# Delta-rule temporaries moved to other buffers, own weight units requested at other points, and five small changes, in a two-block transformer kernel

### Which function is being tuned?

```python
# first block
h = rmsnorm(x, ln_g);  proj = h @ w_in          # cut into gMLP, delta rule, cross attention
out_a = gmlp_spatial_gating(g_u, g_v, ws, bs, ln_g, ln_b) * silu(g_z)
q, k, v = split(causal_conv_silu(concat(d_q, d_k, d_v), conv_w))
o = gated_delta_rule(l2norm(q) * 128**-0.5, l2norm(k), v, g, sigmoid(d_b))
    # by chunk: T = inverse(I + strict(kb k^T * decay)); value = T vb; k_cumdecay = T (kb e^g)
    # v_new = value - k_cumdecay S; o = q_g S + attn v_new; S = S e^g_last + k_dec^T v_new
out_b = rmsnorm(o, dn_g) * silu(d_z)
out_c = softmax(cq mk^T * 128**-0.5) mv * silu(c_z)   # mk, mv = rmsnorm(mem) @ w_mem_kv
x = rmsnorm(x + concat(out_a, out_b, out_c) @ w_out, final_g)
# second block
h = rmsnorm(x, norm_mix_gain);  q_a, k_a, v_a, q_b, k_b, v_b, f, g_a, g_b = split(h @ w_in_2)
o_a = stick_breaking_attention(q_a, k_a, v_a);  o_b = forgetting_attention(q_b, k_b, v_b, log_sigmoid(f + b))
x = x + (sigmoid(g_a) * (o_a @ w_branch_a) + sigmoid(g_b) * (o_b @ w_branch_b)) @ w_out_2
h = rmsnorm(x, norm_ffn_gain);  q = h @ w_query       # 8 heads, two halves of 128
s1, i1 = top_k(q_first . sub_keys);  s2, i2 = top_k(q_second . sub_keys)   # 16 each
gates, ids = softmax(top_k of s1 + s2), i1 * 128 + i2                      # 16 experts a head
x = x + sum_k gates_k * gelu(expert_u[ids_k] . h) * expert_v[ids_k]
out = rmsnorm(x, norm_final_gain)
```

### What was edited?

`xt` and `vb` move from the region A to the lower part of the second half of the `wlo` region, `st`, `vn0` and `kcd` to parts of `xlo` and `xhi`; the order of the slots in the rings is changed to suit, and own units 2 to 6 are requested at other signals. GpSimd begins to lower w_out only after the first `ds_mm`. `LAG` goes from 2 to 1, and DVE picks one tile at a time. The five small changes: X is loaded in halves, and two w_kv units stand ahead of the constants in the queue; a clearing matmul is left out; the second half of the routing, with its exponential, comes after step 3 of the 32; x3 is added by a matmul into the sum of the experts at its start, and the last DVE addition goes away. The diff without most of its context; left out are the halves of X in the sums of squares and one call of `pick_tile`:

```diff
@@ -54,6 +54,7 @@
 STEPS = 2 * PAIR
+ROUTE_AFTER = 3
@@ -79,9 +80,9 @@
 OWN_SLOTS = 4
-FIRST_RING = (S_SPLIT, S_SPLIT + 1, S_WIDE + 3, S_WIDE + 2, S_WIDE + 6, S_WIDE, S_WIDE + 1, S_WIDE + 4, S_WIDE + 5)
-THIRD_PASS = (S_WIDE + 3, S_WIDE + 2, S_WIDE + 6, S_WIDE)
-SECOND_RING = (S_RAW, S_RAW + 1, S_RAW + 2, S_RAW + 3, S_WIDE + 1, S_WIDE + 4, S_WIDE + 3, S_WIDE + 2, S_WIDE + 6, S_WIDE)
+FIRST_RING = (S_SPLIT, S_SPLIT + 1, S_WIDE + 3, S_WIDE + 4, S_WIDE, S_WIDE + 2, S_WIDE + 6, S_WIDE + 1, S_WIDE + 5)
+THIRD_PASS = (S_WIDE + 3, S_WIDE + 4, S_WIDE, S_WIDE + 2)
+SECOND_RING = (S_RAW, S_RAW + 1, S_RAW + 2, S_RAW + 3, S_WIDE + 1, S_WIDE + 6, S_WIDE + 3, S_WIDE + 4, S_WIDE, S_WIDE + 2)
@@ -261,16 +262,16 @@
         dec = at("dec", [P, 16, P], A(40))
-        xt = at("xt", [P, 16, P], A(40))
+        xt = at("xt", [P, 16, P], o_whi + 16 * K)
...
         expr = at("expr", [P, 8, S], A(48))
-        st = at("st", [P, 8, P], A(48))
-        vn = [at("vn0", [P, 8, P], A(52)), at("vn1", [P, 8, P], A(60))]
+        st = at("st", [P, 8, P], o_lo + 4 * K)
+        vn = [at("vn0", [P, 8, P], o_hi + 4 * K), at("vn1", [P, 8, P], A(60))]
...
         odn_rs = at("odn_rs", [P, 8, S], o_T)
-        vb = at("vb", [P, 16, P], A(32))
-        kcd = at("kcd", [P, 8, P], A(16))
+        vb = at("vb", [P, 16, P], o_whi + 16 * K)
+        kcd = at("kcd", [P, 8, P], o_hi + 12 * K)
@@ -498,17 +499,19 @@
             sp.dma_start(cst[:, 0:ONES + 1, :], ap["consts"][:, 0:ONES + 1, :]).then_inc(sg("ones_in"), 16)
-            sp.dma_start(X[:], ap["x"]).then_inc(ends_io, 16)
+            sp.dma_start(X[:, 0:HALF, :], ap["x"][:, 0:HALF, :]).then_inc(ends_io, 16)
             load(ap["w_kv"], U_KV, 0, 3)
+            sp.dma_start(X[:, HALF:, :], ap["x"][:, HALF:, :]).then_inc(sg("x_late"), 16)
+            load(ap["w_kv"], U_KV, 1, 0)
+            load(ap["w_kv"], U_KV, 1, 1)
...
             sp.dma_start(small[:, 16:48], ap["head_rows"]).then_inc(cst_in, 16)
-            for i in range(1, KV_UNITS // RING):
-                for j in range(RING):
-                    load(ap["w_kv"], U_KV, i, j)
+            load(ap["w_kv"], U_KV, 1, 2)
+            load(ap["w_kv"], U_KV, 1, 3)
@@ -544,6 +547,8 @@
             load_own(1)
+            sp.wait_ge(sg("qk_out"), 2)
+            load_own(2)
@@ -551,16 +556,16 @@
             sp.dma_start(chosen[:], ap["chosen"]).then_inc(tab_ld, 16)
+            sp.wait_ge(sg("decayed"), 1)
+            load_own(3)
+            sp.wait_ge(sg("tokens_mm"), 1)
+            load_own(4)
             sp.wait_ge(sg("tokens_mm"), 2)
-            load_own(2)
+            load_own(5)
             sp.wait_ge(sg("ds_mm"), 1)
-            load_own(3)
-            load_own(4)
+            load_own(6)
             load(ap["w_out"], U_OUT, 1, 0)
-            sp.wait_ge(sg("vnew_mm"), 4)
-            load_own(5)
             sp.wait_ge(sg("odn_ss"), 1)
-            load_own(6)
@@ -630,6 +635,7 @@
+            pool.wait_ge(sg("ds_mm"), 1)
@@ -641,7 +647,7 @@
             pool.wait_ge(norm_sum, N_X1 + 1)
-            pool.wait_ge(sg("own_h"), KT // 2)
+            pool.wait_ge(sg("own_h"), KT)
@@ -1064,8 +1070,8 @@
-                act.wait_ge(src, n)
-                act.activation(spare[:, 0:COLS], (x3, result)[n - 1][:], ACT.Square, accum_out=sumsq[:, n - 1:n]).then_inc(sg("own_sq"), 1)
+                act.wait_ge(src, (1, STEPS)[n - 1])
+                act.activation(spare[:, 0:COLS], (x3[:], expert_ps)[n - 1], ACT.Square, accum_out=sumsq[:, n - 1:n]).then_inc(sg("own_sq"), 1)
@@ -1076,12 +1082,17 @@
                     act.dma_start(stacked[n * OWN:(n + 1) * OWN, j, :], parts[n][j * OWN:(j + 1) * OWN, :]).then_inc(sg("stacked"), 16)
+            def gate_weights(head):
+                act.wait_ge(sg("gate_arg"), head + 1)
+                act.activation(gates[:, head, :], gates[:, head, :], ACT.Exp, accum_out=gsum[:, head:head + 1]).then_inc(sg("gate_exp"), 1)
...
                 act.activation(scores[:, half].rearrange("p a n -> p (a n)"), score_ps[head][:, 0:2 * P], ACT.Copy).then_inc(sg("scores_in"), 1)
-                act.wait_ge(sg("gate_arg"), head + 1)
-                act.activation(gates[:, head, :], gates[:, head, :], ACT.Exp, accum_out=gsum[:, head:head + 1]).then_inc(sg("gate_exp"), 1)
+                if head == 0:
+                    gate_weights(0)
@@ -1089,8 +1100,11 @@
                 act.activation(gated[:, t, t % PAIR::PAIR], gates_s[:, t, :], ACT.Copy, scale=acts[:, t:t + 1]).then_inc(sg("gated"), 1)
+                if t == ROUTE_AFTER:
+                    logs_and_exponentials()
+                    gate_weights(1)
             logs_and_exponentials()
-            own_root(sg("own_x"), 2, last_sum_ps)
+            own_root(sg("expert_mm"), 2, last_sum_ps)
@@ -1131,17 +1145,18 @@
-            def pick_tiles(k0):
-                tiles = slice(k0, k0 + 2)
-                pick_own(x_own[:, tiles, :], X[:, tiles, :], masked_x[:])
-                dve.tensor_tensor(h_own[:, tiles, :], x_own[:, tiles, :], gain_mix[:, tiles].unsqueeze(2).broadcast_to([P, 2, OWN]), ALU.mult
-                                  ).then_inc(sg("own_h"), 1)
+            def pick_tile(k):
+                pick_own(x_own[:, k:k + 1, :], X[:, k:k + 1, :], masked_x[:, 0:1])
+                dve.tensor_scalar(h_own[:, k, :], x_own[:, k, :], gain_mix[:, k:k + 1], None, ALU.mult).then_inc(sg("own_h"), 1)
...
                     dve.tensor_tensor(X[:, u, :], unit_ps[:, u % 2, 0:S], X[:, u, :], ALU.add).then_inc(evac[u % 2], 1)
+                    if u < OUT_UNITS - 1:
+                        dve.wait_ge(evac[u % 2], (U_OUT + u) // 2 + 1)
+                        pick_tile(u)
@@ -1152,9 +1167,6 @@
                             dve.tensor_tensor(red_sq2, red_sq2, sq2[u - 1], ALU.add).then_inc(norm_red, 1)
-                    if u % 2 and u < OUT_UNITS - 1:
-                        dve.wait_ge(evac[1], (U_OUT + u) // 2 + 1)
-                        pick_tiles(u - 1)
@@ -1693,7 +1705,8 @@
                 dve.tensor_copy(flat(pq_t)[:, cols], turn_ps[:, cols]).then_inc(sg("turn_kept"), 1)
-                route(head)
+                if head == 0:
+                    route(0)
@@ -1705,12 +1718,12 @@
                                              ALU.mult, ALU.mult, accum_out=dots[:, n:n + 1]).then_inc(sg("dotted"), 1)
+                if t == ROUTE_AFTER:
+                    route(1)
             dve.wait_ge(sg("expert_mm"), STEPS)
-            dve.tensor_tensor(result[:], expert_ps, x3[:], ALU.add).then_inc(sg("own_x"), 1)
-            dve.wait_ge(sg("own_x"), 2)
             dve.wait_ge(sg("own_root"), 2)
-            dve.scalar_tensor_tensor(result[:], result[:], root[:, 1:2], gain_out[:], ALU.mult, ALU.mult).then_inc(sg("result"), 1)
+            dve.scalar_tensor_tensor(result[:], expert_ps, root[:, 1:2], gain_out[:], ALU.mult, ALU.mult).then_inc(sg("result"), 1)
@@ -1995,8 +2008,6 @@
                     pe.wait_ge(sg("inv_pt"), lev * 4 + (g - 3))
-                    if lev == 1:
-                        clear(ps[:, g, :], False)
@@ -2158,8 +2169,8 @@
                         pe.wait_ge(sg(signal), count)
-                if name in ("q", "gate_a") and k % 2 == 0:
-                    pe.wait_ge(sg("own_h"), k // 2 + 1)
+                if name in ("q", "gate_a"):
+                    pe.wait_ge(sg("own_h"), k + 1)
@@ -2199,7 +2210,7 @@
-            LAG = 2
+            LAG = 1
@@ -2377,6 +2388,9 @@
             spread(0)
+            pe.wait_ge(sg("own_x"), 1)
+            pe.wait_ge(sg("turn_kept"), T_KEYS2)
+            mm(expert_ps, ident, x3[:], True, False)
@@ -2384,7 +2398,7 @@
                     z = mm(expert_ps[j * OWN:(j + 1) * OWN], gated[:, t, :], v_rows[t % RING][:, j * COLS:(j + 1) * COLS],
-                           t == 0, t == STEPS - 1)
+                           False, t == STEPS - 1)
```

More of the change, by code:

```diff
@@ L810, in x_squares @@
             def x_squares(qs):
-                norm_squares(N_X, X, [(ends_io, 16)] * 4, T16, qs)
+                norm_squares(N_X, X, [(ends_io, 16), (ends_io, 16), (sg("x_late"), 16), (sg("x_late"), 16)], T16, qs)
             def upper_x(q0):
@@ L1459, in _ @@
             dve.wait_ge(sg("res_sq"), OUT_UNITS)
-            pick_tiles(OUT_UNITS - 2)
+            pick_tile(OUT_UNITS - 1)
             def columns_in():
```

### What does the profiler show before the change?

The page is one execution under the profiler, slowest core; times in us unless marked ns, Lnnn a source line. Parts: engine busy times, 40 slices in busy tenths (PEclk is TensorE's granted clock), DMA queues, the critical chain, the costliest instruction groups (busy, mean ns, idle before and its releaser), DMA issues.

```text
span 1090.1 us, 17239 instructions; the slowest of 8 cores (1084.3 to 1090.1 us)
## 1 busy us (share of the span) xinstructions
PE 897.7 (82%) x7500; PEld 638.1 (59%) x7500; DVE 390.2 (36%) x647; ACT 345.4 (32%) x534; POOL 466.1 (43%) x248
## 2 busy tenths in 40 slices
PE   5999999999999989999998999955656635656555
PEld 5999999999999979887774654440001211101100
DVE  5552002114365857444352331000102166343443
ACT  6553366347366523643432221300000001000011
POOL 1798779688878736276660100000000024323320
PEclk9999999999999989999998999975555667555655
DMA  9955445565754330799999999899999999999996
GB/s 276 307 193 187 163 155 187 167 207 171 228 200 159 134 117 17 248 319 339 342 346 335 340 345 334 299 320 347 347 328 344 353 332 314 338 343 336 339 337 248
DMA packets 43018, 292.70 MB, mean 269 GB/s; under 512 B 5808, under 2 KB 6848, under 8 KB 8128
## 3 DMA queue, kind: packets, MB, share of 16 engines
q1 hardware_dynamic: 32832, 221.99, 60.2%
q0 software_dynamic: 9216, 67.11, 18.0%
q10 hardware_dynamic: 896, 2.51, 0.8%
HBM read 290.92 MB, written 0.28 MB: 267 GB/s over the span
## 4 chain that ended last, share of the span: by engine, by line
PE 56%; DMA 31%; DVE 5%; ACT 3%; POOL 2%; issue 2%; another core or an unknown queue 1%; SPq 0%; POOLq 0%; DVEq 0%; ACTq 0%
PE banks L1719 54%; DMA wown<-in_w_own 14%; DMA v_rows<-in_expert_v,expert 14%; DMA raw<-in_w_kv 3%; PE banks L1802 2%; POOL wlo L603 2%; ACT whi L697 0%; DVE spare L1706 0%; DVE lev_a L1359 0%; DVE ycv L1308 0%; ACT odn_rs L983 0%; ACT odn_rs L984 0%; DVE at__91 L1358 0%; ACT vb L957 0%
## 5 line engine op out<-in xcount | busy, mean ns | idle before, releaser
L603 POOL TENSOR_TENSOR wlo<-raw,whi 128x1024 fp32r<-128x1024 f32 x148 | 368.5, 2509 | 127.7 <-ACT whi L697 127.4
L697 ACT ACTIVATE whi<-raw 128x1024 fp32r<-128x1024 f32 x152 | 158.4, 1057 | 165.0 <-PE banks L1719 155.0
L654 POOL DMA_INDIRECT u_rows<-in_expert_u,expert x32 | 30.2, 943 | 341.4 <-DVE expert L1681 254.8
L1719 PE MATMUL banks<-xhi,whi 128*128 128x256 f32 x1088 | 151.5, 282 | 0.1
L1719 PE MATMUL banks<-xhi,wlo 128*128 128x256 f32 x1088 | 148.2, 278 | 1.2 <-POOL wlo L603 1.2
L1719 PE MATMUL banks<-xlo,whi 128*128 128x256 f32 x1088 | 147.8, 278 | 0.1
L1719 PEld LDWEIGHTS banks<-xhi,whi 128*128 128x128 f32 x1088 | 136.0, 188 | 12.5 <-issue 11.8
L1719 PEld LDWEIGHTS banks<-xhi,wlo 128*128 128x128 f32 x1088 | 135.3, 188 | 1.8 <-POOL wlo L603 1.8
L1719 PEld LDWEIGHTS banks<-xlo,whi 128*128 128x128 f32 x1088 | 135.3, 188 | 0.3 <-DVE xlo L1453 0.3
L1719 PE MATMUL banks<-v_rows,gated 128*32 128x512 f32 x256 | 56.5, 972 | 75.6 <-DMA v_rows<-in_expert_v,expert 72.5
L1706 DVE SCALAR_TENSOR_TENSOR spare<-u_rows,banks 128x1024 f32<-128x1024 f32 x64 | 78.1, 1221 | 103.3 <-DMA u_rows<-in_expert_u,expert 57.9
(11 more groups left out here) (374 smaller groups left out, 1065.5 us busy)
## 6 DMA issues: line engine op xcount, KB each, us to landing
wown<-in_w_own SPq DMA_DIRECT2D x128, 1024.0 KB, 16.8
raw<-in_w_in SPq DMA_DIRECT2D x52, 1024.0 KB, 6.0
raw<-in_w_out SPq DMA_DIRECT2D x16, 1024.0 KB, 13.3
raw<-in_w_kv SPq DMA_DIRECT2D x8, 1024.0 KB, 17.1
mem_in<-in_mem SPq DMA_DIRECT2D x4, 512.0 KB, 10.3
X<-in_x SPq DMA_DIRECT2D x1, 2048.0 KB, 23.7
dec<-rows ACTq DMA_DIRECT2D x1, 1024.0 KB, 6.4
lev_a<-rows ACTq DMA_DIRECT2D x1, 1024.0 KB, 14.0
```

Of the source, the lines that this page charges most:

```text
L603: pool.tensor_tensor(wlo[:, at_half, :, :], raw[:, u % RING, h * HALF:(h + 1) * HALF, :], whi[:, at_half, :, :].bitcast(F32), ALU.subtract ...
L654: pool.indirect_dma_start(rows[:], None, ap[table], bass.IndirectOffsetOnAxis(ap=expert[:, t:t + 1], axis=0)).then_inc(done, 16)
L697: act.activation(whi[:, h if u0 >= U_OUT else (2 * j + h) % 4, :, :], raw[:, j, h * HALF:(h + 1) * HALF, :], ACT.Copy).then_inc(hi_ready, 1)
L1719: return nc.tensor.matmul(o, lhsT, rhs, start=start, stop=stop, **k)
```

### What were the times without the change?

| | |
|---|---|
| time, median of 3 runs | 1094.1 us (1093.61 to 1094.54) |
| profiled execution: its own time / span of the slowest core | 1093.18 us / 1090.1 us |
| busy: PE, DVE, ACT, POOL | 82%, 36%, 32%, 43% |
| moved by DMA | 292.70 MB, mean 269 GB/s |
| GB/s from 400 to 440 us / 480 to 520 us / 750 to 800 us | 38 / 334 / 344 |
| PE busy in the same | 38.77 of 40 us / 40.00 of 40 us / 30.31 of 50 us |
| chain that ended last, shares of the span | PE 56%, DMA 31%, DVE 5%, ACT 3%, POOL 2% |

### What was expected?

PE was taken to bound the kernel before about 475 us, the DMA from there on. Savings summed to 4.4 us from 1094.1, so 1089.7; with a little for other holes 1089.5 us, range 1082 to 1094.

### Faster or slower?

The changed kernel takes 1088.65 us (median of 5 runs, 1086.59 to 1089.03) where the kernel before takes 1094.1 us (5 runs, 1093.61 to 1094.54). The profiled execution took 1086.61 us; its slowest core, core 6, has a span of 1084.8 us (core 4 and 1090.1 us before).

What follows compares the result with a forecast made beforehand.

Steps and rivals of the forecast that it cites:

- the start: First loads: PE's waits of 1.16 and 0.40 us for w_kv, now ahead of half of X and the constants, save 1.5 us.
- the freed slots: Idle DMA at 400 to 435 us: three more own units, 9 us on paper, but should bring almost nothing.
- the second routing: Moved behind four dot steps, it fills the DMA hole at 900 to 905 us, share 0.77: 1.2 us.
- lag and picks: One unit less of lag and single picks act while the DMA is full already; no saving counted.
- the four clearing matmuls left out of the inversion: Four matmuls of 512 bf16 columns fewer where PE is full: an estimated 0.8 us saved.
- The tail: Kernel's end: the final addition, 0.70 us with its handover, leaves what follows the last transfer: 0.9 us saved.
- The feared other side: First w_out lowering, behind the state product, delays GpSimd by two 2.5 us calls before 467 us: 1095 us; slower 0.09.

### Why the forecast of 1089.5 us held, and which of its terms did not

**The main cause is the start: by the ratios 2.7 of the 5.45 us.** The start is the order of the first loads, X in halves with the fourth w_kv unit between them, and the fifth and sixth unit ahead of the constants. With these loads alone put back the ratio to before goes from 0.9943 to 0.9968 (by the medians it is 1.6 us), and 0.8 of the 0.9 MB by which the changed kernel leads at 500 us are gone. Those two intervals just touch; that of the kernel with the slots alone put back, measured on the same chip, lies apart (0.9922 to 0.9950 against 0.9955 to 0.9980), so the start is worth more than the slots. The whole stretch up to about 475 us is bound by PE. Of the 2.55 us by which the first w_out load comes earlier on the mean of the cores, 2.2 us are left at the seventh (466.5 us against 468.7 us), where the DMA takes over, and the lead of 0.9 MB still stands at 870 us, at 1.0 MB. The Trainium skill says in "Perfetto Trace Analysis", section Optimization Strategy, that a kernel can have several regimes in which the most contended engine changes. This trace agrees: PE is busy for 100.00 us of the 100 from 200 us on, the DMA share is 1.00 from 750 to 800 us.

**Mis-sized: the start was put at 1.5 us, from PE's idle rows.** The step that failed is to take PE's idle time as the whole price. From 25 to 40 us PE idled 1.58 us on the mean of the cores before, much as on the one core that was read, and 0.02 us after; but it reached the sums of the memory's squares 2.35 us earlier (36.97 and 34.62 us). On the slowest core of each kernel the matmuls from 31 us to there took 5.74 us before (30.90 to 36.64) and 3.63 us after (31.05 to 34.68): 2.11 us, of which 1.56 us were idle rows. The rest is lost overlap. A row of eight matmuls lasts 1.07 us, but the next one starts 0.91 us behind its start, so that each of the two waits cost 0.16 us more than its idle time, and the row behind each wait was followed after 1.01 and 1.03 us instead of 0.91 us. On these two cores a further 0.8 us lies between 67 and 86 us, where groups of eight followed each 0.94 us before and 0.91 us after; but before the slower pace stands on cores 1, 3 and 4 alone, and after on cores 0 and 2, so that it goes by core and is not shown to come from the change.

**Right: the freed slots bring nothing.** The forecast was that with own units loaded earlier the DMA only idles sooner, since the queue then stops at the w_out loads, whose buffers the first w_out matmuls free. It does stop there. The profile puts that wait to GpSimd, which has to lower the second w_out unit first, behind ACT's rounding and so behind the first w_out matmuls: 20.9 us in four waits from 440 to 480 us. With the slots put back alone 3.2 MB less has landed at 440 us, 0.1 MB less at 475 us, none less at 500 us, and the kernel is no slower (ratio 0.9936 against 0.9943 with them). The mean DMA share of the cores from 440 to 470 us is 0.93 before and 0.64 after. From then on the rate is the limit: 326 to 348 GB/s on the mean of the cores in every stretch of 50 us from 500 to 1050 us. The Trainium skill gives about 358 GB/s as the HBM limit of one core ("DMA: Bandwidth & Descriptors", section Specifications). The trace stays below it.

**Nearly right: the second routing.** Moved behind four dot steps it was to fill a hole in the DMA, put at 1.2 us. On the mean of the cores the DMA share from 895 to 905 us was 0.85 and then 0.90 before, which is 1.2 us idle, and is 0.99 and 1.00 after; with the routing alone put back it is 0.93 and 0.88 from 890 to 900 us, 0.95 us idle. There GpSimd issues nothing for 15.69 us behind the first seven gathers, while DVE routes; after, its stop of 11.15 us comes behind the fifteenth gather, and the share stays at 0.99 or more. By times the ratio goes to 0.9958, 1.6 us, but the intervals overlap and the medians go the other way, so that the trace alone shows it.

**Open: lag and picks.** They were given nothing, since the DMA was held to be full. It is not quite: before, the mean share of the cores from 690 to 710 us is 0.87 and 0.94, where the loads wait for PE, which takes one own unit between the weighings (the matmuls of `wts` and `x1t`) of two tiles. The last weighing ended at 697.5 us before and 694.4 us after on the mean of the cores (701.69 and 694.36 us on the slowest). With the start put back it ended at 697.0 us, with lag and picks put back at 695.3 us, so most of what this stage gained came from the start. With lag and picks put back the ratio goes to 0.9954, 1.2 us, but the intervals overlap, and the 0.3 MB less that has then landed at 700 us is near the rounding of these sums. Neither nothing nor 1.2 us is shown.

**Not gained: the four clearing matmuls left out of the inversion, put at 0.8 us.** The first held PE's next matmul back by 0.30 us before (389.68 to 389.98 us), which would be 1.2 us for four. Between the request of the first own unit and that of the tables behind the inversion PE's busy time did fall, from 28.6 to 28.0 us on the mean of the cores. But the stretch took 30.1 us before and 31.0 us after, since PE's idle time in it rose from 1.4 to 3.1 us, mostly in one or two stops of a core between 391 and 400 us that no signal in the profile explains. This goes with the clearing matmuls and not with the slots: in three profiles of the two kernels that keep them (the kernel before, and the same with the new first loads alone) PE idles 1.25 to 1.55 us there on the mean of the cores, in seven profiles of six kernels without them 2.48 to 3.38 us, and 2.48 us is the one with the slots put back. The forecast took a shorter PE program for a shorter stretch; why the stops grow is not shown, and leaving out the matmuls was not tried alone.

**The tail: 0.9 us forecast, 0.76 us measured.** From the end of the last expert matmul to the end of the last DVE instruction it is 3.55 us on six of the eight cores before and 2.79 us on six after.

The feared other side, that GpSimd's later start on w_out holds up what follows, did not come: the slowest cores of the two kernels are 4.55 us apart at 435 us and 4.54 us at the first wait of w_out, 461.22 and 456.68 us. The parts add up by the ratios to 2.7 + 1.6 + 1.2 - 0.8 (slots) + 0.76 = 5.5 us. That says little: each ratio is uncertain by some 0.0014, 1.5 us, to either side, and the four differences share the ratio of the changed kernel. That the sum of the forecast came out so close is in part luck: a start put too small and clearing matmuls that brought nothing.

### What carries over to other kernels?

Before filling an idle stretch of the DMA with loads, look for the next load in the queue that waits for compute: if everything queued has landed by then, the earlier loads only move the idle time behind them. Count the bytes landed by fixed times instead; a lead that is gone 35 us later is worth nothing, and one that still stands when the DMA gets full reaches the end. In a kernel that is bound first by one engine and then by the DMA, time won at the very start can reach the end: here 2.55 us at the first w_out load came out as some 2.7 us by the ratios. And a wait costs more than its idle row, here 2.35 us for 1.58 us. A shorter program for the busiest engine need not make its stretch shorter; look at its idle time in the same stretch too.

### What did the hardware show that was not expected?

The same work takes different times on different cores and executions: the spans of the profiled execution after go from 1075.5 to 1084.8 us. A part of it is made in the inversion. Busy time in stretches of 2 us on core 4 of before (columns: PE, PEld, DVE, ACT, POOL, granted clock, DMA share, GB/s):

```profile
396.00:398.00 2.00, 0.25 (x8) 0.11 (x3) 0.06 (x1) 0.00 (x0) 0.00 (x0) 0.98 0.12 37
398.00:400.00 2.00, 1.51 (x15) 0.95 (x16) 0.69 (x1) 0.00 (x0) 0.00 (x0) 0.50 0.04 12
...
402.00:404.00 2.00, 2.00 (x44) 2.00 (x42) 1.50 (x4) 0.00 (x0) 0.00 (x0) 0.50 0.00 0
404.00:406.00 2.00, 2.00 (x62) 2.00 (x60) 0.60 (x1) 1.24 (x3) 1.19 (x1) 0.81 0.00 0
406.00:408.00 2.00, 2.00 (x76) 2.00 (x72) 1.29 (x3) 0.88 (x2) 2.00 (x3) 1.00 0.03 8
```

PE stood still for 2.24 us from 396.26 us on for no reason that the profile shows, and the granted clock was then 0.50 (1.2 of 2.4 GHz) until past 404 us although PE was busy again: 44 matmuls in 2 us at 402 us, 76 in 2 us from 406 us on.
